# A two-block transformer kernel: wide first up blocks and adding transfers in the last feed-forward stage

**Profiler page.** One profiled execution on the slowest core, in us unless ns is written; L12 is line 12 of the kernel. 1 busy time (PEld: TensorE's weight loads), 2 busy tenths in 40 slices (PEclk: granted clock), 3 DMA queues, 4 the chain that ended last, 5 costly groups with the idle time before them and its releaser, 6 DMA issues.

```text
span 1014.6 us, 15415 instructions
## 1 busy us (share of the span) xinstructions
PE 1003.4 (99%) x5897; PEld 856.1 (84%) x5899; DVE 798.6 (79%) x1274; ACT 613.0 (60%) x940; POOL 263.8 (26%) x356
## 2 busy tenths in 40 slices
PE   9999999999999999999999999999999999999996
PEld 6877788888888877788888888998888879999995
DVE  6997568788777887668887878897864459999997
ACT  6575566545456475665555556855454549777773
POOL 0572600000000262700000003109947641111112
PEclk9999999999999999999999999999999999999999
DMA  9641445555554351355655554453445578888871
GB/s 361 233 162 59 171 161 201 182 190 202 192 196 157 134 217 44 126 213 172 230 181 205 174 200 166 167 172 140 153 158 188 200 238 219 257 249 264 227 234 42
DMA packets 32506, 188.68 MB, mean 186 GB/s; under 512 B 3632, under 2 KB 3760, under 8 KB 12080
## 3 DMA queue, kind: packets, MB, share of 16 engines
q1 hardware_dynamic: 28112, 179.83, 49.9%
q0 software_dynamic: 4320, 7.87, 4.5%
HBM read 186.63 MB, written 1.05 MB: 185 GB/s over the span
## 4 chain that ended last, share of the span: by engine, by line
PE 96%; DVE 2%; ACT 1%; DMA 0%; issue 0%; POOL 0%; SPq 0%; DVEq 0%
PE pb L807 13%; PE pb L669 9%; PE pb L670 9%; PE pb L672 8%; PE pb L812 8%; PE pb L901 4%; PE pb L902 4%; PE pb L900 4%; PE pb L829 3%; PE pb L826 3%; PE pb L825 3%; PE pb L877 2%; PE pb L876 2%; PE pb L878 2%; PE pb L814 2%; PE pb L1146 2%
## 5 line engine op out<-in xcount | busy, mean ns | idle before, releaser
L2094 DVE TENSOR_TENSOR wlo<-raw,whi 128x2048 fp32r<-128x2048 f32 (+1 forms) x118 | 266.6, 2263 | 75.7 <-ACT whi L1508 74.4
L1508 ACT ACTIVATE whi<-raw 128x2048 fp32r<-128x2048 f32 x143 | 267.9, 1878 | 44.1 <-PE pb L672 34.6
L3068 POOL TENSOR_TENSOR wlo<-raw,whi 128x256 fp32r<-128x256 f32 x268 | 207.4, 811 | 318.5 <-ACT whi L1508 314.9
L669 PE MATMUL pb<-whi,hb 128*128 128x512 f32 x336 | 134.2, 399 | 0.0
L807 PE MATMUL pb<-hb,whi 128*128 128x512 f32 x560 | 133.7, 389 | 0.0
L670 PE MATMUL pb<-wlo,hb 128*128 128x512 f32 x336 | 131.0, 390 | 0.0
L672 PE MATMUL pb<-whi,hb 128*128 128x512 f32 x320 | 124.9, 390 | 0.0
L807 PEld LDWEIGHTS pb<-hb,whi 128*128 128x128 f32 x560 | 105.1, 188 | 22.2
L812 PEld LDWEIGHTS pb<-hb,wlo 128*128 128x128 f32 x640 | 82.1, 191 | 3.1
L812 PE MATMUL pb<-hb,wlo 128*128 128x256 f32 x640 | 83.0, 283 | 0.0
L669 PEld LDWEIGHTS pb<-whi,hb 128*128 128x128 f32 x336 | 63.1, 188 | 14.6 <-issue 2.2
(11 more groups left out here) (498 smaller groups left out, 2111.2 us busy)
## 6 DMA issues: line engine op xcount, KB each, us to landing
raw<-wst SPq DMA_DIRECT2D x159, 1024.0 KB, 4.9
raw<-wst SPq DMA_DIRECT2D x10, 512.0 KB, 4.3
raw<-wst POOLq DMA_DIRECT2D x15, 256.0 KB, 5.4
sums<-wst POOLq DMA_DIRECT2D x15, 256.0 KB, 6.9
gb<-gains SPq DMA_DIRECT2D x3, 512.0 KB, 6.4
XN<-xt SPq DMA_DIRECT2D x2, 512.0 KB, 5.1
X<-x SPq DMA_DIRECT2D x1, 1024.0 KB, 11.9
out<-X SPq DMA_DIRECT2D x4, 256.0 KB, 2.1
```

The costliest lines, as they stand in the source:

```text
L669: e.matmul(o, high[:, s], wh[:, k, :], start=first and k == 0, stop=False)
L1508: e.activation(parts(m)[0][:, 0:w], raw[:, m % RAW, 0:w], ACT.Copy).then_inc(*hi(m))
L2094: e.tensor_tensor(low[:, s], raw[:, m % RAW, s], high[:, s].bitcast(F32), ALU.subtract).then_inc(*lo_v(m))
L3068: g = e.tensor_tensor(wlo[:, split_slot(m), s], raw[:, m % RAW, s], whi[:, split_slot(m), s].bitcast(F32), ALU.subtract)
```

**Timings so far.**

- time, median of 3: 1016.1 us
- time of the profiled execution: 1015.86 us
- its span: 1014.6 us
- PE busy: 1003.4 us (99%)
- DVE busy: 798.6 us (79%)
- ACT busy: 613.0 us (60%)
- POOL busy: 263.8 us (26%)
- HBM read: 186.63 MB
- stretch 926.50 to 937.10 us: PE / DVE / ACT / POOL busy: 10.60 / 9.71 / 8.10 / 1.75 us
- same stretch: DMA share, rate: 0.82, 245 GB/s

**Computes.**

```python
# u: 256 x 1024, w_up: 1024 x 4096, w_down: 4096 x 1024
u = rms_norm(h, norm_mlp_pre[l])
hid = jnp.square(jax.nn.relu(jnp.einsum("btd,df->btf", u, w_up[l])))
m = jnp.einsum("btf,fd->btd", hid, w_down[l])
h = h + rms_norm(m, norm_mlp_post[l])
```

**Patch.** From up tile 6 on (`WIDE`), the first of the two blocks of each up tile is taken by `wide_block`: the high weights multiply the high and the low activations side by side, 512 columns into the whole bank; the low weights multiply the high activations into the left half. VectorE then adds the two halves of the bank (`add_halves`), and ScalarE applies ReLU in SBUF (`relu_up`). The second block stays narrow. For the same tiles VectorE makes only the first half of the low weights. For the other half ScalarE writes minus the high part (`minus_half`), and GpSimd starts a transfer of 512 KB that adds the weights from HBM to it.

```diff
--- before.py
+++ after.py
...
@@ -371,6 +371,8 @@
         s_x, s_ident = sem("s_x"), sem("s_ident")
         s_prm, s_msk, s_out, s_prm2, s_lvl, s_gb = (sem(n) for n in ("s_prm", "s_msk", "s_out", "s_prm2", "s_lvl", "s_gb"))
         s_t1, s_b22, s_q3 = ([sem(f"{n}{i}") for i in range(2)] for n in ("s_t1", "s_b22", "s_q3"))
+
+        s_up_low = [sem(f"s_up_low{i}") for i in range(2)]
 
         def landing(sems, j):
             return sems[j % 2], 16 * (j // 2 + 1)
@@ -422,6 +424,7 @@
         last_out = tile_at[2, "out", 1, 1]
         ODD_SLOT = 3
         EARLY = 3
+        WIDE = 6
 
         def split_slot(m):
 
@@ -824,9 +827,30 @@
                 for k in range(8):
                     e.matmul(b, wh[:, k, s], hh[:, k, :], start=k == 0, stop=False)
                     e.matmul(b, wh[:, k, s], hl[:, k, :], start=False, stop=False)
-                q.wait_ge(*lo_of(m)[m])
+                q.wait_ge(*lo_v[m])
                 for k in range(8):
+                    if k == 4 and j >= WIDE:
+                        q.wait_ge(*landing(s_up_low, j - WIDE))
                     mm = e.matmul(b, wl[:, k, s], hh[:, k, :], start=False, stop=k == 7)
+                mm.then_inc(*(used(m) if i else half_used(m)))
+
+            def wide_block(j, i):
+
+                m = ups[j]
+                wh, wl = (w.rearrange("p (k c) -> p k c", k=8) for w in parts(m))
+                s, both = slice(128 * i, 128 * i + 128), PB[up_bank(j, i)][:, :]
+                high = both[:, 0:L]
+                q.wait_ge(*hi[m])
+                bank_free(up_bank(j, i))
+                for k in range(7):
+                    e.matmul(both, wh[:, k, s], hb2[:, k, :, :].rearrange("p i q -> p (i q)"), start=k == 0, stop=False)
+                q.wait_ge(*lo_v[m])
+                for k in range(4):
+                    e.matmul(high, wl[:, k, s], hh[:, k, :], start=False, stop=False)
+                q.wait_ge(*landing(s_up_low, j - WIDE))
+                for k in range(4, 8):
+                    e.matmul(high, wl[:, k, s], hh[:, k, :], start=False, stop=False)
+                mm = e.matmul(both, wh[:, 7, s], hb2[:, 7, :, :].rearrange("p i q -> p (i q)"), start=False, stop=True)
                 mm.then_inc(*(used(m) if i else half_used(m)))
 
             def last_quarter(t, n, bank, bank_read):
@@ -1467,8 +1491,11 @@
                 for i in range(2):
                     free[up_bank(0, i)] = ff_low[2, 0, i]
                 for j in range(1, 16):
-                    narrow_block(j, 0)
-                    free[up_bank(j, 0)] = ff_low[2, j, 0]
+                    if j >= WIDE:
+                        wide_block(j, 0)
+                    else:
+                        narrow_block(j, 0)
+                    free[up_bank(j, 0)] = halves_added[j] if j >= WIDE else ff_low[2, j, 0]
                     if j > 1:
                         quarter_products(j - 2, 4, 6, 7)
                     narrow_block(j, 1)
@@ -2001,11 +2028,21 @@
 
                 def square_up(j):
                     both = E[:, 2 * (j % 2):2 * (j % 2) + 2, 0:L]
-                    q.wait_ge(*ff_low[2, j, 1])
+                    for i in range(2):
+                        q.wait_ge(*ff_low[2, j, i])
                     if j > 1:
                         q.wait_ge(*gl_done[downs[j - 2]])
                         q.wait_ge(*tokens_sum[j - 2])
                     e.activation((cc, th)[j % 2][:, :, :], both, ACT.Square).then_inc(*squared_u(j))
+
+                def relu_up(j):
+                    first = E[:, 2 * (j % 2), 0:L]
+                    q.wait_ge(*halves_added[j])
+                    e.activation(first, first, ACT.Relu).then_inc(*ff_low(2, j, 0))
+
+                def minus_half(m):
+                    high, low = parts(m)
+                    e.activation(low[:, 1024:2048], high[:, 1024:2048].bitcast(F32), ACT.Copy, scale=-1.0).then_inc(*minus_high(m))
 
                 def quarters_high(j):
                     q.wait_ge(*landed(downs[j]))
@@ -2039,7 +2076,8 @@
                 square_half(n, 1)
                 quarters_high(0)
                 for j in range(16):
-                    evict(j, 0)
+                    if j < WIDE:
+                        evict(j, 0)
                     if j > 1:
                         features_high(j - 1)
                     if j:
@@ -2050,6 +2088,8 @@
                         sums_high(j - 1)
                     if 1 < j < 15:
                         upper_block(j)
+                    if j >= WIDE:
+                        relu_up(j)
                     evict(j, 1)
                     square_up(j)
                     if j == 0:
@@ -2062,6 +2102,9 @@
                         split(ups[j + 2])
                     if EARLY < j < 15:
                         quarters_high(j)
+                    if WIDE <= j + 2 < 16:
+                        q.wait_ge(*hi[ups[j + 2]])
+                        minus_half(ups[j + 2])
                 features_high(15)
                 q.wait_ge(*product[1])
                 q.wait_ge(*squared_u[14])
@@ -2089,7 +2132,7 @@
                 q.wait_ge(*hi[m])
                 if slot_before(m) is not None:
                     q.wait_ge(*used[slot_before(m)])
-                s = slice(CH // 2 if low_shared(m) else 0, w)
+                s = slice(CH // 2 if low_shared(m) else 0, CH // 2 if m in ups[WIDE:] else w)
                 high, low = parts(m)
                 e.tensor_tensor(low[:, s], raw[:, m % RAW, s], high[:, s].bitcast(F32), ALU.subtract).then_inc(*lo_v(m))
 
@@ -2955,12 +2998,20 @@
                     q.wait_ge(*tokens_hi[j])
                     e.tensor_tensor(tokens_low[j % 2], token_sums, tokens_high[j % 2].bitcast(F32),
                                     ALU.subtract).then_inc(*tokens_lo(j))
+
+                def add_halves(j):
+                    q.wait_ge(*half_used[ups[j]])
+                    q.wait_ge(*squared_u[j - 2])
+                    e.tensor_reduce(E[:, 2 * (j % 2), 0:L], PB[up_bank(j, 0)][:, :].rearrange("p (h q) -> p q h", h=2), AX.X,
+                                    ALU.add).then_inc(*halves_added(j))
                 weight_sums(0)
                 split(downs[0])
                 features_low(0)
                 for j in range(16):
                     if j > EARLY and j < 15:
                         split(ups[j + 1])
+                    if j >= WIDE:
+                        add_halves(j)
                     if j > 1:
                         split(downs[j - 1])
                     if j > 1:
@@ -3141,6 +3192,10 @@
             root("post1")
             for j in range(15):
                 weight_blocks(j)
+                if WIDE <= j + 2 < 16:
+                    m = ups[j + 2]
+                    q.wait_ge(*minus_high[m])
+                    e.dma_start(parts(m)[1][:, 1024:2048], wst[m, :, 1024:2048], accum_op=ALU.add).then_inc(landing(s_up_low, j + 2 - WIDE)[0], 16)
             for t in (1, 0):
                 post_gain(t)
             root("post2", (1, 0))
```

More of the change, by code:

```diff
@@ L354, in program @@
         (hi, squares, diag, hh_done, proj0, qk_a, gate_exp, relu, tanh_h, exped, pt_a, last_v, ce_turned, mix_hh, act,
-         ff_low, ff_cc, ff_tanh, gh_done, gated, normed_a, sums_hi, tokens_hi, squared_u, upper_copied) = act_all = signals(
+         ff_low, ff_cc, ff_tanh, gh_done, gated, normed_a, sums_hi, tokens_hi, squared_u, upper_copied, minus_high) = act_all = signals(
             SQ, "hi squares diag hh_done proj0 qk_a gate_exp relu tanh_h exped pt_a last_v ce_turned mix_hh act "
-                "ff_low ff_cc ff_tanh gh_done gated normed_a sums_hi tokens_hi squared_u upper_copied")
+                "ff_low ff_cc ff_tanh gh_done gated normed_a sums_hi tokens_hi squared_u upper_copied minus_high")
         (lo_v, x_new, mean_sq, hl_done, proj1, roped, qk_v, zeroed, pos_done, scored, cmp_v, maxed, normed, selected,
          mix_hl, pt_v, dve, ff_sum, ff_conv, ff_glu, gl_done, level_w, picked, b_used, divisor, sums_lo, tokens_sum, tokens_lo,
-         total, summed_w, partial) = dve_all = signals(
+         total, summed_w, partial, halves_added) = dve_all = signals(
             VQ, "lo_v x_new mean_sq hl_done proj1 roped qk_v zeroed pos_done scored cmp_v maxed normed selected "
                 "mix_hl pt_v dve ff_sum ff_conv ff_glu gl_done level_w picked b_used divisor sums_lo tokens_sum "
-                "tokens_lo total summed_w partial")
+                "tokens_lo total summed_w partial halves_added")
         lo_g, powed, zero_g, roped_g, ones_set, pool, gain_g = pool_all = signals(
```

**After the run.** Run time went up by 2.6%.

The changed kernel takes 1042.31 us, the median of four runs (1040.78 to 1044.67), against 1016.21 us before: 26.1 us or 2.6% slower, ratio 1.026 with an interval of 1.0247 to 1.0273.

What follows compares the result with a forecast made beforehand. It took TensorE as busy throughout, but a DMA loop of 10.9 to 11.9 us against 10.55 as losing 0.3 to 1.3 us over nine steps; less 2 us slack and 1.0 gain, 1 to 9 net: 1020.5 us, range 1014.9 to 1030.

Steps and rivals of the forecast that it cites:

- TensorE saves at most 1.0 us over ten steps: In the wide block, 8 long products replace 16 short ones, 1.82 instead of 1.92 us; 0.1% of the kernel.
- VectorE's reduction does not stall TensorE: After the wide block, a reduction of perhaps 0.7 us must answer within nine products, about 2.05 us; no stall expected.
- A loop closes over the landing of the old transfer, ScalarE's copy, the negation and the issues: In each step, a loop through landing, copy, negation, issue and next transfer takes 10.9 to 11.9 us against 10.55.
- 3.9 us beside the landing: The loop's other parts: copy 1.90, negation 0.95, issue 0.88 and hand-overs 0.15 us.
- The old transfer, behind the new one, lands after 7 to 8 us: On GpSimd's queue, the old adding transfer, started about 4 us later, lands after 7 to 8 us instead of 5.3.
- the 2 us of slack: About 2 us that VectorE and ScalarE were taken to have spare, subtracted from the loop's loss over nine steps.
- The low end of my sum: The smallest net loss forecast for the stage: 1 us, from 0.3 us per step over nine steps less slack and gain.
- The new half megabyte is up to 3 us per step: On the DMA engines, the new adding transfer costs up to 3 us per step, at 5.6 us per MB.
- 0.32 for no change: The chance given to the whole kernel's time staying within 0.2%, beside 0.64 for slower and 0.04 for faster.
- a case of 1015.1 us with the landing short: Strongest opposing case: the old transfer's landing stays below 6.7 us, the loop fits in the step, the kernel takes 1015.1 us.

**Why the time rose more than predicted.**

The prediction was 1020.5 us, between 1014.9 and 1030; the changed kernel took 1042.31.

**The main cause.** The adding transfer of 512 KB per step made the stage wait for the DMA engines, in two ways. In either order it takes about 3 us of all 16 engines, and with the rest they need 11.66 us where a step lasted 10.55: with GpSimd's queue reordered so that the old transfer goes first, the kernel took 1027.81 us, 12.1 more than its kernel before, with the engines full. In the change's order the old first adding transfer also stands behind the new one and lands after 9.6 us instead of 5.3, and since the new one waits for a negation that waits for that landing, the step becomes 13.4 us: 14.0 us more, 26.1 in all. A later start of the old transfer costs nothing by itself (1015.19 us with the late start but no new transfer), nor does the wide block (1015.22 us). With the new transfer in place but not adding, which needs less of the engines, the kernel took 1023.53 us. No run separates the two parts of the order, the place behind the new transfer and the wait for the negation.

**TensorE saves at most 1.0 us over ten steps: right in mechanism.** The wide block took 2.77 us against 2.88, 1.1 us over ten. With it alone the kernel was 0.5 us faster, which the interval does not separate from nothing.

**VectorE's reduction does not stall TensorE: right for the reduction.** With the wide block alone there is no such wait. After the change the profile does show TensorE waiting 19.9 us for it, but VectorE comes to it late because it waited 36.4 us for the old adding transfer. The name beside a wait is the last link, not the cause.

**A loop closes over the landing of the old transfer, ScalarE's copy, the negation and the issues: right.** I had 3.9 us beside the landing; measured are 13.33 - 9.6 = 3.7 us.

**The old transfer, behind the new one, lands after 7 to 8 us: here the prediction failed.** It took 9.6 us (9.4 to 10.1 over nine steps). The three adding transfers of a step run behind each other on one queue while 2 MB of weights move on the other: the new one landed after 5.5 us at 945.9, the next 4.6 us later at 950.5, the last 3.4 us later at 953.9. I had added the new transfer's own 3 us to an undisturbed 5.3 and less than nothing for sharing. The loop was therefore 13.3 and not 10.9 to 11.9 us, the loss 2.8 us per step and not 0.3 to 1.3. With 9.6 in the same sum, 9 x (9.6 + 3.9 - 10.55) = 26.6 us, and 23.6 less the 2 us of slack and the gain of 1.0; the kernel lost 26.1. The 2 us of slack had no row behind them and do not show: nine steps lost 25.6 us, the two profiled executions differ by 24.9. The low end of my sum was also mis-added: nine times 0.3 less these 3 us is about 0, not 1.

**The new half megabyte is up to 3 us per step: right, but used in one place only.** With the old transfer put first, the adding transfers took 6.1 us of a step, 3.1 more than before. I let the 3 us lengthen a landing and never added up the engines, the second step that failed. The profile had the parts, in 900 to 990 us before:

```profile
q1 hardware_dynamic: 2448, 17.30, 52.7%
```

The weight loads (q1) took 52.7% and the adding transfers (q0) 28.0% of the engines, 5.6 and 3.0 us of a step; with 3.0 more that is 11.6, above 10.55. That sum alone gives 9 x 1.05 = 9.5 us as a floor, and 11.66 us per step was measured with the order repaired. So 0.32 for no change, and a case of 1015.1 us with the landing short, should not have stood: however short one landing is, the engines' time does not fit the old step.

The Trainium skill, page DMA: Bandwidth & Descriptors, section SWDGE vs HWDGE vs iDMA, says that queues started by GpSimd and by SyncE feed the same engines, which go round-robin between them. The runs agree that they share the engines: with the old transfer put first, GpSimd's queue q0 had 52.4% and SyncE's q1 47.2% of them, and loads that landed in 6.2 us before took 9.7. That the engines alternate is not shown by any run here. In its section Rules for kernel authors the page says that an accumulating transfer reads its destination and writes it later. That would fit the higher price of an adding transfer, told below, but no run here shows the reading itself.

**What to carry to other kernels.**

Before moving arithmetic from an engine to adding transfers, add up the DMA engines' time per step, with adding transfers at their own measured price per megabyte, and compare it with the step: 80% busy on average had room for 2 us here, not for 3. An engine that starts transfers in order is a queue as well: put a transfer that waits for a late product behind those that are needed early. Here that alone gave back 14.0 of 26.1 us. Relieving VectorE was worth nothing here: with the wide block alone and the full subtraction VectorE was busy 82.1 of 84.0 us, and TensorE was busy throughout.

**What the runs showed of the hardware.**

An adding transfer started by GpSimd cost the engines twice what a weight load did per byte. With the new transfer in place and the old one put first, over 81.63 us, GpSimd's queue q0 took 0.524 x 81.63 / 7.41 = 5.8 us of all 16 engines per megabyte, SyncE's q1 0.472 x 81.63 / 14.68 = 2.6. Without the addition the same 512 KB, still started by GpSimd, come to about 4.2 us per megabyte (an estimate: of q0's 36.4 us in 80.35, 3.7 MB of old adding transfers at 5.7 take 21.1, which leaves 15.3 for 3.7 MB). So the addition explains part of the price; what the rest is (rows half as long, the queue) was not tried.

After some short gaps TensorE lost its clock for a while. In the kernel before, the granted clock is 1.00 throughout this stage. After the change, TensorE stood for 2.4 us, ran at full rate for about 1 us, and then at half; its timeline and the granted clock (last but two) say:

```profile
940.49 0.38 PE L828 MATMUL pb<-hb,whi 128*128 128x256 f32 x1 [2.38 <-DVE E L3005]
...
942.00 0.42 PE L828 MATMUL pb<-hb,whi 128*128 128x256 f32 x1
942.22 0.41 PE L829 MATMUL pb<-hb,whi 128*128 128x256 f32 x1
```

```profile
941.00:942.00 1.00, 1.00 (x8) 1.00 (x8) 1.00 (x1) 1.00 (x2) 1.00 (x2) 0.74 0.39 25
942.00:943.00 1.00, 1.00 (x6) 1.00 (x6) 1.00 (x2) 1.00 (x3) 0.14 (x1) 0.50 0.58 82
```

Products are 0.22 us apart there instead of 0.12, the lower level of 1.2 GHz against 2.4. It happened at two of the nine waits for the reduction, of 3.09 and 2.38 us, while four others of 2.55 to 2.78 us left the clock at 1.00: the length of the gap alone does not decide it. It hid inside the wait for the DMA loop: the two steps with the lower clock lasted 13.28 and 13.34 us, the others 13.10 to 13.78.
